# One fixed order of some 330 steps for another in the first stage of a hybrid attention and expert-lookup layer

## The diff under test

The list in `prologue()` is replaced from the first value step on. The set of steps is the same, each once; their order differs. Among the differences: key and value steps of tile 2 alternate more finely, the means of the token rows are taken in other places, steps of tiles 4 and 5 lie elsewhere among those of attention and the output projection, key steps of tile 7 begin before those of tile 6, value steps of tiles 5 and 6 alternate, and `norm2` of piece 0 and the last two parts of its first choice come after value steps of tile 7. No other function is touched; the places in PSUM and the counts of semaphores follow from the list.

```diff
-        *some("split_w", 1, count=8), *some("value", 0, count=1), *some("value", 1, count=1), *some("value", 0, first=1, count=3),
-        *some("value", 1, first=1, count=1), ("token_rms", 0), *some("value", 0, first=4, count=3), *some("value", 1, first=2, count=1),
-        ("key_sums", 0), ("key_norm", 0), *some("value", 1, first=3, count=1), ("split_x", 2), ("own_squares",),
-        *some("value", 1, first=4, count=1), *some("value", 0, first=7, count=1), ("key_sums", 1), ("value_out", 0),
-        *some("value", 2, count=1), *some("value", 1, first=5, count=2), ("own_root",), *some("key", 2, count=1), ("turn_k", 0),
-        *some("key", 2, first=1, count=1), ("key_norm", 1), *some("key", 2, first=2, count=1), *some("value", 2, first=1, count=2),
-        ("own_norm",), ("token_rms", 1), *some("key", 2, first=3, count=2), ("value_out", 1), *some("value", 1, first=7, count=1),
-        ("constants",), ("conv_in", 0, 0), ("conv_in", 0, 1), *some("value", 2, first=3, count=2), *some("key", 2, first=5, count=1),
-        ("split_x", 3), *some("value", 2, first=5, count=1), *some("key", 2, first=6, count=1), ("token_rms", 2), ("conv_in", 1, 0),
-        ("turn_k", 1), *some("key", 2, first=7, count=1), *some("value", 2, first=6, count=1), ("key_sums", 2), ("key_norm", 2),
-        ("conv_in", 1, 1), ("value_out", 2), *some("value", 2, first=7, count=1), ("q",), ("glu",), *some("key", 3, count=1), ("taps", 0),
-        *some("key", 3, first=1, count=3), *some("value", 3, count=1), *some("key", 3, first=4, count=2), ("taps", 1), ("split_x", 4),
-        ("turn_k", 2), ("q_sums",), ("token_rms", 3), ("conv_in", 2, 0), ("q_norm",), ("key_sums", 3), *some("key", 3, first=6, count=1),
-        ("taps", 2), *some("key", 3, first=7, count=1), ("turn_q",), *some("value", 3, first=1, count=1), ("taps", 3), ("key_norm", 3),
-        *some("value", 3, first=2, count=3), ("taps", 4), ("taps", 5), ("conv_in", 2, 1), *some("value", 3, first=5, count=2),
-        ("conv_in", 3, 0), ("conv_in", 3, 1), *some("value", 3, first=7, count=1), *some("key", 4, count=1), ("turn_k", 3), ("taps", 6),
-        ("conv_in", 4, 0), ("conv_in", 4, 1), ("value_out", 3), ("taps", 7), ("ln_mean",), *some("key", 4, first=1, count=2), ("ln_var",),
-        ("max", 0, 0), *some("value", 4, count=1), ("exp", 0, 0), *some("key", 4, first=3, count=1), ("short",), ("scores", 0, 0),
-        *some("key", 4, first=4, count=1), *some("value", 4, first=1, count=1), *some("key", 4, first=5, count=3), ("turn_probs", 0, 0),
-        ("split_x", 5), *some("value", 4, first=2, count=2), ("key_sums", 4), ("copy_probs", 0, 0), *some("value", 4, first=4, count=1),
-        ("scores", 0, 1), *some("value", 4, first=5, count=1), ("ln_out",), ("outputs", 0, 0), *some("value", 4, first=6, count=1),
-        ("max", 0, 1), ("exp", 0, 1), ("turn_probs", 0, 1), ("mix_conv", 0), *some("value", 4, first=7, count=1), ("max", 0, 2),
-        ("scores", 0, 2), ("copy_probs", 0, 1), ("exp", 0, 2), ("scores", 0, 3), ("outputs", 0, 1), ("key_norm", 4), ("max", 0, 3),
-        ("turn_probs", 0, 2), ("exp", 0, 3), *some("key", 5, count=1), ("scale", 0, 0), ("copy_probs", 0, 2),
-        *some("key", 5, first=1, count=1), ("scale", 0, 1), ("turn_probs", 0, 3), ("outputs", 0, 2), ("split_x", 6),
-        *some("key", 5, first=2, count=1), ("scale", 0, 2), ("scale", 0, 3), *some("key", 5, first=3, count=1), ("copy_probs", 0, 3),
-        ("outputs", 0, 3), ("turn_k", 4), ("combine", 0), ("combine_squares", 0), ("copy_a", 0), ("combine_sums", 0), ("combine_norm", 0),
-        ("value_out", 4), *some("key", 5, first=4, count=1), *some("w_out", 0, count=3), ("add_x", 0), ("turn_a", 0),
-        *some("w_out", 0, first=3, count=3), ("copy_h2", 0), *some("w_out", 0, first=6, count=1), ("norm2_sum", 0),
-        *some("w_out", 0, first=7, count=1), ("norm2_squares", 0), *some("key", 5, first=5, count=2), ("turn_h2", 0), ("rms_sum", 0),
-        *some("query", 0, 0, count=2), ("split_x", 7), *some("query", 0, 0, first=2, count=2), *some("key", 5, first=7, count=1),
-        ("copy_query", 0, 0), ("key_sums", 5), ("turn_query", 0, 0), *some("key", 6, count=1), ("copy_turned", 0, 0),
-        *some("key", 6, first=1, count=2), ("match", 0, 0), ("copy_match", 0, 0), ("first_eight",), *some("key", 7, count=1),
-        ("gathers", 0, 2), *some("key", 6, first=3, count=3), *some("key", 7, first=1, count=3), ("key_norm", 5),
-        *some("key", 7, first=4, count=3), ("turn_k", 5), *some("choose", 0, 0, count=1), ("spread_h2", 0),
-        *some("key", 6, first=6, count=1), ("gathers", 2, 4), ("norm2", 0), *some("key", 6, first=7, count=1),
-        *some("key", 7, first=7, count=1), *some("value", 5, count=1), ("key_sums", 6), *some("value", 5, first=1, count=3), ("key_norm", 6),
-        ("gathers", 4, 6), *some("value", 5, first=4, count=2), ("key_sums", 7), *some("choose", 0, 0, first=1, count=1), ("value_out", 5),
-        ("turn_k", 6), ("key_norm", 7), *some("choose", 0, 0, first=2, count=1), *some("value", 6, count=2),
-        *some("choose", 0, 0, first=3, count=1), ("keep_gain",), *some("value", 5, first=6, count=2), *some("value", 6, first=2, count=1),
-        *some("choose", 0, 0, first=4, count=1), *some("value", 6, first=3, count=3), *some("choose", 0, 0, first=5, count=1),
-        ("value_out", 6), *some("value", 6, first=6, count=2), *some("value", 7, count=6), *some("choose", 0, 0, first=6, count=1),
-        ("value_out", 7), *some("value", 7, first=6, count=2), ("gathers", 6, 10), ("turn_k", 7),
+        *some("split_w", 1, count=8), *some("value", 0, count=1), ("token_rms", 0), *some("value", 0, first=1, count=4),
+        *some("value", 1, count=2), ("key_sums", 0), ("split_x", 2), *some("value", 0, first=5, count=1),
+        *some("value", 1, first=2, count=2), ("key_norm", 0), *some("value", 1, first=4, count=1), *some("value", 0, first=6, count=1),
+        *some("value", 1, first=5, count=1), *some("value", 0, first=7, count=1), *some("value", 1, first=6, count=1),
+        *some("key", 2, count=1), ("key_sums", 1), *some("value", 2, count=1), ("own_squares",), ("value_out", 0),
+        *some("key", 2, first=1, count=1), *some("value", 1, first=7, count=1), ("turn_k", 0), *some("value", 2, first=1, count=2),
+        ("key_norm", 1), ("value_out", 1), ("own_root",), ("turn_k", 1), ("own_norm",), ("split_x", 3), *some("key", 2, first=2, count=1),
+        ("constants",), ("token_rms", 1), ("token_rms", 2), *some("value", 2, first=3, count=2), ("token_rms", 3),
+        *some("key", 2, first=3, count=1), *some("value", 2, first=5, count=1), *some("key", 2, first=4, count=1), ("key_sums", 2),
+        *some("key", 2, first=5, count=1), ("conv_in", 0, 0), *some("key", 2, first=6, count=1), ("conv_in", 0, 1),
+        *some("value", 2, first=6, count=1), ("conv_in", 1, 0), ("conv_in", 1, 1), *some("key", 2, first=7, count=1), ("key_norm", 2),
+        *some("value", 2, first=7, count=1), ("glu",), ("q",), ("taps", 0), *some("key", 3, count=1), ("turn_k", 2),
+        *some("key", 3, first=1, count=4), ("q_sums",), ("value_out", 2), ("taps", 1), *some("key", 3, first=5, count=2),
+        *some("value", 3, count=1), ("q_norm",), ("split_x", 4), ("turn_q",), *some("key", 3, first=7, count=1), ("taps", 2),
+        ("conv_in", 2, 0), *some("value", 3, first=1, count=2), ("taps", 3), ("key_sums", 3), *some("value", 3, first=3, count=2),
+        ("taps", 4), ("conv_in", 2, 1), ("conv_in", 3, 0), *some("key", 4, count=1), ("key_norm", 3), ("conv_in", 3, 1), ("taps", 5),
+        ("turn_k", 3), *some("value", 3, first=5, count=1), ("taps", 6), ("taps", 7), *some("value", 3, first=6, count=2), ("value_out", 3),
+        ("split_x", 5), ("conv_in", 4, 0), ("scores", 0, 0), ("ln_mean",), ("conv_in", 4, 1), *some("key", 4, first=1, count=1), ("ln_var",),
+        ("max", 0, 0), *some("key", 4, first=2, count=1), *some("value", 4, count=2), *some("key", 4, first=3, count=1), ("exp", 0, 0),
+        *some("key", 4, first=4, count=1), *some("value", 4, first=2, count=1), *some("key", 4, first=5, count=1), ("short",),
+        *some("key", 4, first=6, count=2), ("ln_out",), ("key_sums", 4), ("turn_probs", 0, 0), ("max", 0, 1),
+        *some("value", 4, first=3, count=1), ("scale", 0, 0), ("scores", 0, 1), ("max", 0, 2), ("copy_probs", 0, 0), ("exp", 0, 1),
+        ("scores", 0, 2), *some("value", 4, first=4, count=1), ("key_norm", 4), ("outputs", 0, 0), ("turn_probs", 0, 1),
+        ("copy_probs", 0, 1), *some("value", 4, first=5, count=1), ("max", 0, 3), ("exp", 0, 2), *some("value", 4, first=6, count=1),
+        ("outputs", 0, 1), ("copy_probs", 0, 2), ("turn_probs", 0, 2), ("scale", 0, 1), ("scores", 0, 3), *some("key", 5, count=1),
+        ("scale", 0, 2), ("outputs", 0, 2), ("exp", 0, 3), ("turn_probs", 0, 3), ("copy_probs", 0, 3), ("mix_conv", 0), ("turn_k", 4),
```

(21 more changed lines are left out.)

## The computation

```python
# SEQ = D_MODEL = 1024, one layer
h = rmsnorm(x, norm1_g)
z = h @ w_in                       # q, k, v of 512 columns each, and 1280 for two convolutions
q, k = rmsnorm(q), rmsnorm(k)      # per head of 64
p = softmax(mask(q @ k.T * scale)) # 4 heads, two maps each, causal
a = rmsnorm((p[0] - lam * p[1]) @ v) * (1 - lam_init)
u = silu(group_layernorm(conv31(cf_a * sigmoid(cf_gate))))
c = sc_b * conv3(sc_c * sc_x)
x = x + concat(a, u, c) @ w_out
# expert lookup ("peer"), 8 heads, 16 of 128*128 experts for each head and token
h = rmsnorm(x, norm2_g)
q = h @ wq
s_top, i_top = top_k(q . keys, 16)             # for both halves of the query
sel_s, eid = top_k(s_top[0] + s_top[1], 16)
g = softmax(sel_s)
x = x + sum(g * gelu(u_tab[eid] . h) * v_tab[eid])
```

## Baseline

| what | before |
|---|---|
| time, median of 3 runs | 577.43 us |
| profiled execution, its own time | 583.45 us |
| its span on the slowest core (core 4) | 581.6 us |
| spans of the 8 cores | 577.7 to 581.6 us |
| mean granted TensorE clock of the cores | 0.787 to 0.806 |
| busy: PE, DVE, ACT, POOL | 427.8, 328.7, 217.1, 169.1 us |
| moved by DMA | 172.76 MB, of it 134.23 MB by the software queue (gathers) |

### Its profile

How to read it: one execution, slowest core, us unless ns; L and a number is a source line. 1 busy time by engine, 2 the same in 40 slices (tenths; PEclk the granted TensorE clock), 3 DMA queues, 4 the chain that set the end, 5 groups by cost and what they waited for, 6 DMA issues and landing times.

```text
span 581.6 us, 5719 instructions; the slowest of 8 cores (577.7 to 581.6 us)
## 1 busy us (share of the span) xinstructions
PE 427.8 (74%) x1790; PEld 203.9 (35%) x1794; DVE 328.7 (57%) x802; ACT 217.1 (37%) x555; POOL 169.1 (29%) x167
## 2 busy tenths in 40 slices
PE   7989999989974777849658558656765665666656
PEld 6869688747841332524112102101210210010113
DVE  3886687424656549624764493485367348533343
ACT  4633225521243394725252343334324223422222
POOL 3021210013342333315333334323333433233230
PEclk9999999999997797879898757665756866555558
DMA  7996767532999999999999999999999999999994
GB/s 215 313 326 223 214 183 255 180 91 101 303 327 328 335 336 335 321 331 335 335 335 331 334 332 339 322 329 326 333 338 340 332 331 335 334 333 338 331 334 164
DMA packets 26717, 172.76 MB, mean 297 GB/s; under 512 B 3136, under 2 KB 3264, under 8 KB 8768
## 3 DMA queue, kind: packets, MB, share of 16 engines
q0 software_dynamic: 18720, 134.23, 69.3%
q1 hardware_dynamic: 7664, 37.91, 20.0%
q10 hardware_dynamic: 304, 0.27, 0.2%
HBM read 171.87 MB, written 0.52 MB: 296 GB/s over the span
## 4 chain that ended last, share of the span: by engine, by line
DMA 48%; PE 29%; DVE 10%; ACT 4%; issue 4%; SPq 2%; another core or an unknown queue 1%; POOL 1%; POOLq 0%; DVEq 0%; ACTq 0%
DMA rows<-in_table,expert 40%; PE out_ps L736 10%; PE out_ps L882 6%; DVE rows L1421 5%; PE turn_ps L701 4%; DMA own<-in_own_t 3%; DMA wq_late<-in_wq 3%; DMA rows<-in_table,last_halves 3%; PE turn_ps L775 2%; PE turn_ps L835 2%; PE wide_ps L758 1%; PE wide_ps L798 1%; PE wide_ps L710 1%; ACT act_out L1073 1%
## 5 line engine op out<-in xcount | busy, mean ns | idle before, releaser
L882 PE MATMUL out_ps<-rows,diag 128*64 128x512 f32 x512 | 196.6, 864 | 130.4 <-ACT diag L1076 128.9
L1421 DVE CUSTOM_DVE_ANT_0 rows<-rows,h 128x1024 f32<-128x1024 f32 x128 | 155.5, 1224 | 134.8 <-DMA rows<-in_table,expert 133.4
L648 POOL DMA_INDIRECT rows<-in_table,expert x126 | 135.0, 1071 | 269.5 <-PE out_ps L882 248.8
L882 PEld LDWEIGHTS out_ps<-rows,diag 128*64 128x64 f32 x512 | 33.8, 173 | 260.2 <-ACT diag L1076 253.6
L1071 ACT ACTIVATE act_out<-act_in 128x1 f32<-128x1 f32 x128 | 25.8, 202 | 226.2 <-DVE act_in L1421 226.1
L1076 ACT ACTIVATE diag<-ident_dup,act_out 128x64 f32<-128x64 f32 x128 | 44.5, 348 | 4.2
L653 POOL TENSOR_TENSOR group_r<-group_r,minus_half 128x8 f32<-128x8 f32 x11 | 20.1, 1823 | 71.8 <-DVE group_r L1214 71.6
L1073 ACT ACTIVATE act_out<-act_out,gate 128x1 f32<-128x1 f32 x128 | 37.7, 294 | 4.5
L701 PE MATMUL turn_ps<-own,w_conv 128*128 128x188 f32 (+2 forms) x160 | 22.3, 295 | 0.9 <-issue 0.5
L835 PE MATMUL turn_ps<-wq_pair,h2T 128*64 128x256 f32 x160 | 21.1, 407 | 2.3 <-DMA wq_pair<-in_wq 1.4
L701 PEld LDWEIGHTS turn_ps<-own,w_conv 128*128 128x128 f32 x160 | 21.5, 190 | 1.8 <-DVE own L1139 0.8
(11 more groups left out here) (208 smaller groups left out, 592.7 us busy)
## 6 DMA issues: line engine op xcount, KB each, us to landing
wq_pair<-in_wq SPq DMA_DIRECT2D x3, 2048.0 KB, 13.2
w_conv<-in_w_conv SPq DMA_DIRECT2D x5, 1024.0 KB, 11.9
w_kv<-in_w_kv SPq DMA_DIRECT2D x8, 512.0 KB, 12.5
x_tok<-in_x_tok SPq DMA_DIRECT2D x8, 512.0 KB, 12.4
w_out<-in_w_out SPq DMA_DIRECT2D x2, 2048.0 KB, 10.9
wq_late<-in_wq SPq DMA_DIRECT2D x2, 2048.0 KB, 15.6
w_q<-in_w_q SPq DMA_DIRECT2D x1, 2048.0 KB, 15.7
rows<-in_table,expert POOLq DMA_INDIRECT x126, 20.4
```

The costliest lines, as they stand in the source:

```text
L648: pool.indirect_dma_start(rows[buffer][:], None, table, bass.IndirectOffsetOnAxis(ap=expert[:, g:g + 1], axis=0)).then_inc(gathered[buffer ...
L882: last = pe.matmul(sum_place(g // SLOTS, half), diag[g % DIAGS][:], rows[rows_at(g)[0]][:, D + half * HALF:D + (half + 1) * HALF], start=F ...
L1421: dve.tensor_tensor_reduce(out=row[:, 0:D], in0=row[:, 0:D], in1=h2[g // SLOTS][:], scale=1.0, scalar=0.0, op0=ALU.mult, op1=ALU.add, accu ...
```

## On the chip

The kernel now needs 0.65% less time.

The kernel after takes 574.4 us against 577.86 us for the kernel before: ratio 0.9935, interval 0.9918 to 0.9951. Two of the six executions of the kernel after were in a slower state of the chip (597.72 and 598.57 us) and are left out of the ratio.

The account below looks back on a forecast made before the run. The prediction took the DMA to bound the kernel from about 142 us. About 2 us given back less about 1.2 us of new idle time made the first gather 0.8 us earlier, passed on whole: 576.6 us, range 573.8 to 580.0.

Parts of the forecast that it names:

- 2 us given back round the output projection and the query: Ahead of the first gather: two key steps as fillers give back about 2 of 2.2 us of TensorE waits.
- 1.2 us of new idle time in attention: Attention stretch: fewer fillers stand where the fourth head's maximum and exponential are done, priced at about 1.2 us of idle time.
- the end moves only with the first gather or with a queue that runs dry: From about 142 us: only the first expert request, or the queue emptying before the buffer ring turns over, moves the end.
- The other side: After gathers begin: late norm of h2 delays first sums by 4 us, queue empties once, 580 us; slower had chance 0.25.

## Review

### Why the prediction was right, and where its size was off

The time fell by 3.75 us to 574.4 us (ratio 0.9935, 0.9918 to 0.9951). The forecast was 576.6 us with a range of 573.8 to 580.0: the direction and the range held, the gain was nearly five times the 0.8 us that was forecast. That 0.8 us was a difference of two terms, 2 us given back round the output projection and the query less 1.2 us of new idle time in attention. The first had nearly the right size for a partly wrong reason, the second did not come at all, and a stretch near the start, worth 1 us by itself, was left out.

**The main cause.** TensorE idles less ahead of the first gather of expert rows: from 20 us to that gather 4.8 us before and 1.4 us after, mean of the cores. The matmuls that lead up to it are the same, and the gather goes out 4.1 us sooner (138.1 and 134.0 us). Of the 4.1 us, 3.4 are this idle time, 0.3 is idle time in the first 20 us (3.9 and 3.6 us), and 0.25 lies between the inverse root on POOL for the norm of h2 and the gather (9.76 and 9.51 us). A second kernel with the old order up to the match of the first query, with the new one only behind it, had 4.1 us of idle time and its gather at 137.1 us, so a single execution gives these differences to about 1 us. From 142 us on the DMA is full in both kernels (busy share 0.97 and 0.98 over the last 330 us and more) with the same 172.76 MB, so the end comes sooner by about as much. With the new order only up to the projection of q the kernel gained 1.0 us, with it only from there to the match of the first query 1.9 us, with it only behind the match nothing (ratio 1.0001, 0.9990 to 1.0013).

**What bounds the kernel.** The prediction said that the end moves only with the first gather or with a queue that runs dry. It held to 2 us: over the kernel after and six other orders, with first gathers from 134.0 to 137.5 us, the stretch from there to the end of the span was 436.4 to 438.4 us. Only the profiled execution of the kernel before, 5.6 us over that kernel's median, had 441.7.

**The gaps round the output projection and the query.** The prediction counted two waits of TensorE ahead of the first query product, 0.8 us for h2T (the tokens of that query, normed and transposed) and 1.4 us for the weights, and gave about 2 us of them back by filler steps. The wait of 1.4 us isn't there: it stands ahead of the product at 171.18 us, that of the second query, 33 us behind the first gather. What did stand ahead of the gather was 0.83 us for h2T, 0.75 us at the turn of the combined heads and 0.17 us where they are combined, and the new order filled all three: idle time from 110 us to the gather fell from 1.7 to 0.1 us. Two moves of key steps alone took the wait for h2T away and made the kernel 1.0 us faster (0.9983, 0.9972 to 0.9993). So filler steps do what the prediction said, the term is 1.6 us and not 2, and that it came so near was in part luck.

**The price in attention.** The prediction took off 1.2 us, since between the last scores and the transposes of the last probabilities only one key step and one output product are left. This step failed: idle time from 80 to 110 us fell, from 0.5 to 0.1 us. The kernel after, core 0, with rows of PE, DVE and ACT put together for this stretch:

```profile
106.23 0.38 PE L764 MATMUL wide_ps<-mask,ident_b 128*128 128x512 bf16 x1
...
107.14 1.05 PE L779 MATMUL turn_ps<-values,probT 128*128 128x128 f32 x8
108.21 0.65 PE L771 MATMUL wide_ps<-ident,prob 128*128 128x128 f32 x4
...
107.37 0.69 ACT L1004 ACTIVATE prob<-wide_ps,neg_max 128x512 f32<-128x512 f32 x1 [1.21 <-DVE neg_max L1266]
...
106.65 0.69 DVE L1266 TENSOR_REDUCE neg_max<-wide_ps 128x1 f32<-128x512 f32 x1 [2.60 <-PE wide_ps L764]
```

The maximum (0.69 us) and the exponential (0.69 us) fit between the end of the scores and the transposes at 108.21 us, which follow the output product without a gap. The prediction gave no durations for these two; together they are 1.4 us, and the fillers left cover them.

**The stretch that was left out.** The prediction looked at TensorE from 110 us on. Idle time between 20 and 50 us was larger, 2.5 us, and fell to 1.1 us; with the front of the new list alone it was 0.6 us. TensorE stood there 1.6 us on average for the split of x of tile 2. On DVE that split stood behind the norm of key tile 0, which waited 1.8 us for POOL. The Trainium skill, "PSUM — Partial Sum Buffer", section "Engine vs sequencer instructions", says that the queue of VectorE is strictly first in, first out, and that matmuls start in program order; the trace agrees, the input of the split being ready at 28.28 us and the split starting at 31.86.

But moving the split ahead of that norm, alone, gave only 0.9993 (0.9983 to 1.0003). On core 1 it was done at 30.6 us, and the product still waited until 33.00 us, for two reasons. Its PSUM place came free only behind that same norm; and the norm came later than before, because the power on POOL that it waits for (128x8 numbers raised to -0.5) took 2.54 us with the split running on DVE beside it and 1.64 us without, on every core. So 0.9 us of what the move could gain went to POOL. That the move makes the power longer is shown, by a kernel that differs in this move only; why it does is not.

With the whole new list 0.17 us of wait is left on the core where it had been 2.43, though the power takes 2.54 us there too: two more value steps of tile 1 (0.69 us each) stand ahead of the first product of tile 2, the power starts 0.7 us sooner (28.68 and 29.36 us), and the move of the split gives 0.3 us. These shares are read from one core; more value steps alone were not run. The Trainium skill, "Perfetto Trace Analysis", section "Matmuls", advises to let independent groups of matmuls rotate through PSUM banks, so that one is emptied while the next is computed; two places were in rotation here, and the wait of 2.28 us with the split alone moved shows that this does not help while the older one waits for its reader.

**The other side.** The prediction saw the danger of slower in the late norm of h2 and the late parts of the choice, if they held up the first sums by 4 us. The eleventh gather came 32.9 us behind the first instead of 32.3, 0.6 us and not 4. With the part of the order behind the match alone the time did not change.

**What stays open.** The gains of the new order up to the projection of q alone and from there to the match alone add to 2.9 us (ratio 0.9949 as a product); the whole list has 3.75 us, and the intervals of the two reach it. The two moves of key steps and the move of the split together measured 0.9993 (0.9982 to 1.0004) where the two moves of key steps had measured 0.9983 (0.9972 to 0.9993); whether the move of the split takes something back can't be told from these. Why the power on POOL is longer beside the split was not looked into. The one gap of the new order, 1.0 us at the transposes of key tile 1, was not tried.

### What to carry to other kernels

Where a DMA-bound stage follows a stage bound by one engine, add up that engine's idle time from its first instruction to the one that starts the DMA stage, every stretch of it, before a reorder is priced: here half of the idle time (2.5 of 4.8 us) lay between 20 and 50 us, far from the place where the hand-over is. Look up when a wait happens before it is counted: a total over 185 us put a wait of the second query, at 171 us, ahead of a gather at 138. A row names only the wait that ends last; ask what the second condition is before its releaser is moved, and whether the instruction, in its new place, runs beside one that it makes longer. In this kernel a new order of steps behind the point where the DMA is full was worth nothing (ratio 1.0001).

### What had not been expected

A split moved out of the way left the wait almost as long under another name: 2.43 us for DVE's split on core 1 of the kernel before, 2.28 us for DVE's hand-over behind the key norm with the split alone moved. And a power of 128x8 numbers on POOL took 2.54 us instead of 1.64 with that split running on DVE at the same time, on all 8 cores. A move of a step of 0.69 us can show in the time of a kernel of 578 us, but only just: with two key steps moved at the first query it took 577.17 us, ratio 0.9983 (0.9972 to 0.9993), and with the split moved as well 577.45 us, ratio 0.9993 (0.9982 to 1.0004).
